# Moving the SSM input projection and the sliding-window attention into one stretch ahead of the SSM loop

### What is the reference?

```python
y_p = macaron_half_ffn(y_p, *ffn1)
q, k, v, u = split_projection(rmsnorm(y_p, mix_norm[i]), w_in[i])   # 512 | 128 | 128 | 512 wide
attn = swa_prompt(q, k, v, rel_bias, sinks[i])       # window 128, blocks of 128 queries, 8 heads in 2 groups
ssm, s_re, s_im = s5_block(u, x0, *ssm_w)            # complex diagonal SSM over time, then GELU and GLU
y_p = y_p + jnp.concatenate([attn, ssm], axis=-1) @ w_out[i]
y_p = macaron_half_ffn(y_p, *ffn2)
```

### What does the change do?

The projection loop now covers only q and k (chunks 0 to 4). The code of a u group becomes a function `u_group`, with banks 4 to 7 in place of 0 to 3. After v and its stores, and before `ssm_begin`, a new loop runs over the four u chunks and their five token tiles; after each of the first 16 of the 20 u groups it records one whole attention block with its `back`. `hT_free` is then the end of the last u group. The SSM loop calls `ssm_main(i_)` without attention and without `mid`. The number of instructions that compute something is the same.

```diff
-        for ch in [0, 1, 2, 3, 4, 6, 7, 8, 9]:
+        def u_group(kt, ti, wv, t_w, b):
+            t0, n = TT[ti]
+            pp = self.ps[b]
+            t_p = None
+            for kc in range(KC):
+                t_p = P.op('pe', lambda e, kc=kc, t0=t0, n=n, pp=pp, wv=wv: e.matmul(
+                    pp[:, :n], wv[:, kc, :], hT[:, kc, t0:t0 + n], start=(kc == 0), stop=(kc == KC - 1)),
+                    waits=([t_w, self.ps_rd[b], self.aT_rd] if kc == 0 else []) + [self.tok_h[(kc, ti)]],
+                    signal=(kc == KC - 1))
+            if ti % 2 == 0:
+                t_e = P.op('dve', lambda e, kt=kt, t0=t0, n=n, pp=pp: e.tensor_copy(
+                    out=self.uT[:, kt, t0:t0 + n], in_=pp[:, :n]), waits=[t_p])
+            else:
+                t_e = P.op('act', lambda e, kt=kt, t0=t0, n=n, pp=pp: e.activation(
+                    out=self.uT[:, kt, t0:t0 + n], in_=pp[:, :n], func=AF.Copy), waits=[t_p])
+            tok_u[(kt, ti)] = t_e
+            self.ps_rd[b] = t_e
+            return t_p
+
+        for ch in [0, 1, 2, 3, 4]:
...
+        bi = 0
+        ucnt = 0
+        t_lastu = None
+        for ch in (6, 7, 8, 9):
+            wv, t_w, wi = self.ws_load(win[:, :, ch * 128:(ch + 1) * 128], lambda t: t[:, 0:1024].rearrange("p (k n) -> p k n", k=KC))
+            for ti in range(len(TT)):
+                t_lastu = u_group(ch - 6, ti, wv, t_w, 4 + ucnt % 4)
+                ucnt += 1
+                if bi < 16:
+                    attn_block(bi)()
+                    bi += 1
+            self.ws_release(wi, t_lastu)
+        while bi < 16:
+            attn_block(bi)()
+            bi += 1
+        self.hT_free = t_lastu
         if do_ssm:
             self.ssm_begin()
...
-            back = attn_block(i_)
-            if not do_ssm:
-                back()
             if do_ssm:
                 kt_, pl_ = i_ // 4, i_ % 4
-                self.ssm_main(i_, back)
+                self.ssm_main(i_)
```

### What does the profiler show before the change?

The page is one execution under the profiler, slowest core; times in us unless marked ns, Lnnn a source line. Parts: engine busy times, 40 slices in busy tenths (PEclk is TensorE's granted clock), DMA queues, the critical chain, the costliest instruction groups (busy, mean ns, idle before and its releaser), DMA issues.

```text
span 1710.8 us, 20849 instructions; the slowest of 8 cores (1700.7 to 1710.8 us)
## 1 busy us (share of the span) xinstructions
PE 1418.4 (83%) x7382; PEld 619.2 (36%) x7382; DVE 617.5 (36%) x1163; ACT 468.9 (27%) x809; POOL 192.7 (11%) x277
## 2 busy tenths in 40 slices
PE   2739999999998768956757675896999999999993
PEld 0214444444443323511212122342444444444440
DVE  1512335532236543355445451335222222222225
ACT  2512130011110034165656462306211101111005
POOL 0000000000000000055344342000000000000000
PEclk9969999999998979967868676896999999999995
DMA  7241222312221112200000002021122122221215
GB/s 188 68 98 30 38 38 35 53 35 38 38 41 26 15 13 23 29 5 0 1 0 1 1 1 56 13 39 24 32 38 38 28 35 50 38 37 30 35 18 202
DMA packets 41780, 65.19 MB, mean 38 GB/s; under 512 B 16904, under 2 KB 21800, under 8 KB 41648
## 3 DMA queue, kind: packets, MB, share of 16 engines
q0 software_dynamic: 23072, 41.20, 15.5%
q1 hardware_dynamic: 18608, 22.67, 4.4%
HBM read 95.90 MB, written 11.17 MB: 63 GB/s over the span
## 4 chain that ended last, share of the span: by engine, by line
PE 73%; ACT 10%; issue 6%; DMA 4%; DVE 4%; SPq 1%; POOL 1%; DVEq 0%; ACTq 0%; POOLq 0%
PE ps L339 18%; PE ps L297 18%; PE ps L302 18%; PE ps L517 4%; PE ps L796 3%; DMA xT_s<-xT 3%; PE ps L1276 3%; PE ps L237 2%; ACT sq L233 2%; PE ps L1155 1%; PE ps L1282 1%; PE ps L630 1%; ACT aT_s L1313 1%; DVE hT_s L1014 1%; PE ps L609 1%
## 5 line engine op out<-in xcount | busy, mean ns | idle before, releaser
L302 PE MATMUL ps<-hT_s,ws 128*128 128x512 bf16 (+1 forms) x1760 | 353.3, 344 | 26.5 <-DVE aT_s L311 26.5
L297 PE MATMUL ps<-hT_s,ws 128*128 128x512 bf16 (+1 forms) x1760 | 354.9, 345 | 7.9 <-ACT sg L308 5.8
L339 PE MATMUL ps<-aT_s,ws 128*128 128x512 bf16 (+1 forms) x1760 | 326.9, 348 | 0.0
L311 DVE TENSOR_TENSOR aT_s<-ps,sg 128x512 bf16<-128x512 f32 (+1 forms) x220 | 131.0, 598 | 452.1 <-PE ps L302 434.1
L308 ACT ACTIVATE sg<-ps 128x512 f32<-128x512 f32 (+1 forms) x220 | 114.6, 523 | 577.4 <-PE ps L297 575.6
L302 PEld LDWEIGHTS ps<-hT_s,ws 128*128 128x128 bf16 x1760 | 151.6, 98 | 195.2 <-issue 31.1
L297 PEld LDWEIGHTS ps<-hT_s,ws 128*128 128x128 bf16 x1760 | 152.4, 99 | 179.0 <-issue 16.2
L339 PEld LDWEIGHTS ps<-aT_s,ws 128*128 128x128 bf16 x1760 | 150.7, 99 | 169.7 <-issue 11.4
L343 DVE SCALAR_TENSOR_TENSOR xT_s<-ps,xT_s 128x512 f32<-128x512 f32 (+1 forms) x160 | 93.9, 596 | 188.6 <-PE ps L339 188.5
L233 ACT ACTIVATE sq<-xT_s 128x512 bf16<-128x512 f32 (+1 forms) x160 | 80.2, 546 | 284.0 <-PE ps L237 240.7
L237 PE MATMUL ps<-sq,ones_s 128*128 128x512 bf16 (+1 forms) x160 | 71.6, 477 | 89.3 <-ACT sq L233 88.0
(11 more groups left out here) (268 smaller groups left out, 1065.0 us busy)
## 6 DMA issues: line engine op xcount, KB each, us to landing
ws<-wgu POOLq DMA_DIRECT2D x44, 512.0 KB, 5.2
ws<-wd POOLq DMA_DIRECT2D x32, 352.0 KB, 4.4
xT_s<-xT SPq DMA_DIRECT2D x4, 2048.0 KB, 21.7
yT<-xT_s SPq DMA_DIRECT2D x4, 2048.0 KB, 7.5
ws<-win POOLq DMA_DIRECT2D x9, 256.0 KB, 4.4
ws<-wout POOLq DMA_DIRECT2D x8, 256.0 KB, 4.1
stage_s<-scr_f SPq DMA_DIRECT2D x16, 64.0 KB, 3.1
ks<-cK_nat SPq DMA_DIRECT2D x1, 992.0 KB, 9.1
```

Of the source, the lines that this page charges most:

```text
L297: t_g = P.op('pe', lambda e, kc=kc, t0=t0, n=n, gps=gps, wv4=wv4: e.matmul(gps[:, :n], wv4[:, 0, kc, :], hT[:, kc, t0:t0 + n], start=(kc = ...
L302: t_u = P.op('pe', lambda e, kc=kc, t0=t0, n=n, ups=ups, wv4=wv4: e.matmul(ups[:, :n], wv4[:, 1, kc, :], hT[:, kc, t0:t0 + n], start=(kc = ...
L311: t_a = P.op('dve', lambda e, jj=jj, t0=t0, n=n, ups=ups, sg=sg: e.tensor_tensor(out=aT[:, jj, t0:t0 + n], in0=ups[:, :n], in1=sg[:, :n], ...
L339: t_y = P.op('pe', lambda e, jj=jj, t0=t0, n=n, yps=yps, wv3=wv3: e.matmul(yps[:, :n], wv3[:, jj, :], aT[:, jj, t0:t0 + n], start=(jj == 0 ...
```

### How fast was the old version?

| | us |
|---|---|
| median of the 2 runs shown | 1769.95 |
| the 2 runs | 1721.22 and 1818.68 |
| the profiled execution, slowest core | 1712.31 |
| its span, first to last instruction | 1710.8 |
| cores of the profiled execution | 1700.7 to 1710.8 |

### Did it help?

The kernel needs nearly the same time, 0.39% more.

The changed kernel takes 1724.82 us (median of 43 runs), the kernel before 1716.03 us (median of 42 runs); the ratio is 1.0039 with a 95% interval of 1.003 to 1.0049. By the ratio the change makes the kernel slower by 0.4%, about 6.7 us (the two medians lie 8.8 us apart): far less than 2%, but clear of zero.

The account below looks back on a forecast made before the run. The SSM loop was taken as bound by a chain of waits across engines, the feed-forward stages by PE. Terms -28.6 + 102.0 - 71.0 = +2.4 us on 1717 gave 1720 us; range 1698 to 1778.

Parts of the forecast that it names:

- In the new stretch no pause of PE is longer than about 1 us. So full clock: Stretch of u and attention: PE's pauses too short to lower the clock, so 102.0 us rather than 159.8.
- The base: Starting time of the kernel before: 1717 us, taken between the profiled 1712.3 and the faster shown run, 1721.2.
- u leaves the projection: Gapless projection ahead of the loop: four u chunks leave it, -28.6 us; later weight loads costed at nothing.
- The new stretch: u groups and attention blocks ahead of the SSM loop: 102.0 us at full clock, 159.8 at low clock.
- the 4 us taken for delays: In the new stretch: allowance for late Exps behind small u groups and for ACT evictions of u.
- The loop: SSM loop without attention: 244.5 us where it was 315.5, -71.0; range 240 to 251.
- PE's clock inside y: SSM loop: y group after z assumed at full clock; low clock would add 1.7 us each, 5 in all.
- A: Rival: clock falls in the new stretch's 16 blocks, about +60 us; chance 0.15.
- B: Rival: y and its Gelu or late tables limit the loop's speedup; sum +25 to +50 us; chance 0.13.
- C: Rival: y is hidden too in the loop, sum -31 us, 1.8% faster; chance 0.06.
- D: Rival: the change does nothing to the loop; excluded as far as L645 goes, since it leaves DVE's queue.
- a gain of more than 2% needs a clean iteration shorter than 11.56 us: SSM loop: an iteration waiting for nothing outside itself takes 11.56 us; a larger gain must shorten it.

Follow-up runs that it names:

- after: The changed kernel itself, u groups and attention blocks interleaved ahead of the SSM loop; 1724.82 us, ratio 1.0039 to the kernel before.
- the repeated u groups: All u groups first, then attention blocks, with a full u group computed again ahead of each of the 16 blocks; 1744.54 us, ratio 1.016.
- the best kernel here: Changed kernel with y spread, tables recorded late, blocks 0 to 3, 7, 11 and 15 in the loop, others behind full u groups; 1669.97 us, ratio 0.9747.
- y in three steps: Changed kernel with each quarter's y groups spread: l = 3, then l = 2, then l = 1 and 0, behind successive iterations' z; 1702.2 us, ratio 0.9915.

### Where the prediction failed, and what of it held

The forecast of a time within 2% held, and 1724.8 lies in the range. The mechanism held too: hidden PE time was exchanged for visible PE time. What failed is the size of the change. The sum said +2.4 us, "almost exactly" a balance; the ratio says +6.7 and the spans +7.7, and that is a difference that the measurement can tell from none. The step that failed is "In the new stretch no pause of PE is longer than about 1 us. So full clock", and with it the 102.0 us of the new stretch: on the three cores that end last the clock fell there, and the stretch took 104.9 us. By the steps of the working:

- *The base.* 1717 us was taken between the profiled execution and the faster run shown; the kernel before takes 1716.0. Off by 1 us.
- *u leaves the projection:* -28.6 forecast. The -28.8 of the ledger agree by luck, since 2.0 us of them are an earlier start. By its own length the projection with v got 26.8 us shorter on the core shown and 28.2 on four others. Of what is missing, 0.45 us is a new wait of PE for DVE inside v, on every core; the other 1.4 go with a clock of 0.57 from 651 to 655, where core 1 has 1.00. The later weight loads on POOL's queue cost nothing that shows.
- *The new stretch:* 102.0 forecast, 102.4 measured on five cores, 104.9 on the three slowest. This is the term that was mis-sized, by 2.9 us where it decides the time. The 6.18 us of a block with a full u group is exact. Of the 4 us taken for delays, the late Exps behind small u groups were 3 x 1.13 = 3.4 us, and the ACT evictions of u cost nothing that shows; the 1.00 us for v's last PSUM bank was not in the sum. So 102.4 is near 102.0 partly by luck. What the sum lacked is the clock: the late Exps were counted as pauses, but not as something behind which it can fall, though in the earlier trace rows it had come out both ways behind half-idle windows. With these pauses taken out, the stretch was 99.8 us on all eight cores, and the ratio fell from 1.0039 to 1.0006.
- *The loop:* -71.0 forecast, -70.3 measured, and 246 us lies within the 240 to 251. Inside, small errors of both signs: iteration 6 took 12.4 us instead of 11.56 (POOL's L1171 stands ahead of its products there; 12.0 and 11.7 in iterations 10 and 14) and the iterations with the sample step 0.9 us more, three times; against it, iteration 6 began at +32.0 instead of +33.1, and the last y got 1.4 us shorter (35.2 to 33.8, from the start of its iteration to the end of y). PE's clock inside y, named as an unknown, was full in the group after z, as assumed.
- *Behind the loop:* nothing forecast, and no effect of the change shows there; the ledger's +1.9 is the scatter of one landing.

On the two slowest cores, by the stages' own lengths, that is -26.8 + 104.9 - 70.3 = +7.8 us, off by 1.8 + 2.9 + 0.7; the earlier start and the later landing cancel. On the mean of the cores the span grew by 6.8 us, and the three terms are off by 1.0, 1.4 and 1.5: no single one of them holds the whole miss.

The rivals: *A*, the low clock in the stretch, came true in after in one small part only (0.97 over the stretch on three cores, 1.00 on five), but it is real: without u between the blocks the clock is at 0.73 to 0.86 and the time 27 us longer, and the repeated u groups show that PE's work between the blocks keeps it up. The Trainium skill (TensorE: Matmul & The Clock Gate, on psum-queue depth-cycling) says that brief pauses between groups of matmuls can make the clock swing. On three cores of after the trace agrees at two pauses of three; on the other five, behind the same pauses, the clock stays at 1.00. The kernel without interleaving agrees with it (0.73 to 0.86). *B* falls: the loop took 246 us. *C* (faster) was priced at -31 us as if it belonged to this change; in after y is not hidden. Its premise, that hiding y is worth some 30 us, is borne out in part: 20.8. *D* was excluded, and is.

One judgement of the working was too narrow. It held that a gain of more than 2% needs a clean iteration shorter than 11.56 us. That weighed "all blocks in the loop" against "none". Clean iterations take a block for nothing, iterations 3, 7 and 11 for 2.5 us or less, and the best kernel here is 2.5% faster than before with iterations of 11.5 us.

### What carries over to other kernels?

When work is moved out from under a latency-bound loop, first ask which iterations really pay for it. Here five of 16 blocks were free. Of the 70 us that the others cost, 14 came from the order of ACT's queue; with that order and y in three steps, seven blocks (0 to 3, 7, 11 and 15) cost the loop under 5 us (230.5 against 225.9, means over the cores). Blocks 4, 5, 8, 9, 12 and 13, beside y, were not put back in any kernel here, and y in three steps was not tried with all blocks in the loop. Price the stretch that receives the work not only by its busy time but by its longest pauses, for it was behind these that the clock fell. And compare all cores before a microsecond or two of a ledger is put down to a change: here three cores carried the falls, a landing scattered by 1.8 us, and v's end by some us from core to core.

### What was not expected of the hardware?

- A fall of the clock can outlast its cause. In the kernel without interleaving, one pause of 1.32 us was followed, on the core shown, by 26 us (732 to 758) at 0.50 with PE busy 3.5 to 4.0 of each 4 us. Two more cores show such a stretch at 0.50; on the other five the clock fell and rose again many times. With u groups between the same blocks, and pauses of mostly 0.20 us, it was 0.98 on all eight.
- Pauses of the same length do not decide alike: behind the same three pauses of 1.13 us, in one execution of one program, the clock fell twice on three cores and not at all on five. What decides is not shown.
- A product of 128x64 on DVE took 0.96 us beside a POOL operation, 0.23 without. The recurrence's sum over 511 columns takes 1.60 us beside POOL in nearly every iteration of after; at 794.08 of before, POOL being idle since 790.6, it took 0.68.
